# Two layers of a hybrid attention and mixture-of-experts trunk: the combine between the gate and up products, and small orders around norms, routing and first loads

## The chip, the cores and the metric

The kernel runs on one core of one Trainium2 chip. The metric is the time of one execution on the device in microseconds (us). Three runs of the kernel before took 1407.77, 1410.14 and 1412.21 us; the median is 1410.14 us.

## The reference, cut to what matters

256 tokens of width 1024 go through two layers; all of it is float32. In outline:

```
for l in range(2):
    mod = (silu(c) @ w_ada[l] + b_ada[l])            # six vectors of 1024
    sh1, sc1, gt1, sh2, sc2, gt2 = split(mod, 6)
    h = rms_norm(x, g_mix[l]) * (1 + sc1) + sh1
    z = h @ w_in[l]       # A: q, k, v (8 heads of 64) | B: q (8 heads), k, v (2 heads) | two gates
    x = x + gt1 * mixer(z)                            # two attentions, gated, one output projection
    h = rms_norm(x, g_ffn[l]) * (1 + sc2) + sh2
    p = softmax(h @ w_router)                         # 32 experts in 4 groups
    two experts of the best group per token, weights normalised
    for e in the two experts:
        y = (silu(h @ w_gate[e]) * (h @ w_up[e])) @ w_down[e]
        x = x + gt2 * weight * y
```

w_gate[e] and w_up[e] are 1024 x 512, w_down[e] is 512 x 1024: 2 MB each, 6 MB an expert, 192 MB a layer.

## The kernel before, in words

Five engines run hand-written streams and wait for each other by semaphores. SyncE (SP) issues nearly all the weight transfers in one fixed order (`weight_items`, `expert_items`), each 2 MB ("item") into one of nine buffers: seven in `ring`, two in `extra`; the two in `extra` hold other data outside the experts. SP may issue an item when the product that used the buffer before is done (`used`, `stream`).

**Start.** SP issues the first conditioning item ada(0), then x, the first constants (identity, ones), ada(1) to ada(3), the bias b_ada, and then the first piece of w_in. TensorE (PE) transposes x (L1402), multiplies ada(0) into bank 7 (L1454), sums the squares of x (`norm`, L1419), takes ada(1), holds its clock up with `keep_clock` (L1411; each call of n issues n // 4 products of 256 columns), spreads rstd over the partitions (L1428, "RB"), and takes ada(2) and ada(3). VectorE (DVE) copies the row (L999), PE turns it into columns (L1809, "AC"), DVE makes `mod` and `mscale` (L1030, L1037), ScalarE (ACT) modulates the eight chunks of hT (L776), and PE begins the z products (L1471), which wait for the chunks one by one.

**Mixer.** The z products go by kind: qa, ka, kb, qb, va; kb holds B's k and v and has 256 columns, the others 512. After each kind PE transposes the normed and rotated tiles of the kind before (`qk_T`, L1481), which DVE makes. Sixteen heads follow (`scores`, `probs_T`, `values`); gate products and the remaining conditioning items are laid between them (`filler`, `IN_HEADS`). A conditioning item is either multiplied directly (`DIRECT`, 8 products), or ACT or DVE first adds its two halves and PE takes the sum by 4 products; an item in `CARRIED` is added by DVE to the sum of the one before (L1006, L1017) and PE takes only the last of such a run.

**Routing.** `project_out` makes the new x by quarters of two chunks (L1579), DVE adds them to xT (L1185). `token_major` (L1602) transposes x to token-major tiles H2(q), ACT sums their squares (L782) and later scales them into h2 (L788). PE makes router logits, holds its clock (L1411), ranks the tokens ("POS", L1629 to L1632), one `keep_clock`, gathers the tokens of the first 128 slots ("XS", L1643), and makes "RANK" (L1649, L1650).

**Experts.** Expert e takes 64 slots of tokens. For e from 0 to 33, PE does: gate(e) (L1668, 16 products of 64 rows), for e < 6 a gather of further slots (L1657), up(e) (L1668), combine(e-2) (L1701: adds the weighted result of the expert before last to the accumulators in four banks), down(e-1) (L1689), and the transposes of the hidden rows of e (L1677, L1679). ACT and DVE make tanh, the two products and the copies in between (L907, L1301, L1303, L911, L1309), POOL copies the next expert's tokens (L708). The buffers of gate, up and down items are given back at the ends of the products that read them, and each goes to the item of the same sort three experts on.

## Time and profile before

| what | value |
| --- | --- |
| median of three runs | 1410.14 us |
| the profiled execution | 1409.89 us, of it 1408.0 us from first to last instruction |
| mean granted TensorE clock | 0.998 of full |
| late up items, longest transfer chains of the two layers | 39.29 and 37.97 us from issue to landing |
| PE busy | 1375.0 us (98%) |
| PEld (weight loads) busy | 858.1 us (61%) |
| DVE, ACT, POOL busy | 431.3, 212.9, 39.6 us |
| read from HBM | 507.85 MB, 361 GB/s over the span |

How to read it: all engines but PE are far from full; PE's busy share is near one since its products are pipelined and its record includes their drain. The stages of the trace are: start to 34 us, mixer of the first layer to 247 us, routing to 264 us, its experts to 713 us, the norm and mixer of the second layer to 934 us, routing to 951 us, experts to 1399 us, and the output.

### The profile page before, as it was taken

How to read it: one execution, taken by the hardware profiler on the slowest of the kernel's cores; microseconds unless marked ns; L12 is line 12 of the kernel's file. 1: busy time of each engine (PE TensorE's matmuls, PEld its weight loads, DVE VectorE, ACT ScalarE, POOL GpSimd, SP SyncE). 2: the span in 40 equal slices, each digit the busy share in tenths (PEclk: the TensorE clock that was granted, in tenths of full speed). 3: DMA queues.
4: the chain of work that ended last, by engine and by line, in shares of the span. 5: the costliest groups of instructions: out<-in, count | busy, mean ns of one | idle time of the engine just before them, and what ended most of it. 6: DMA issues, size and time to landing. Idle time of an engine off the chain costs nothing.

```text
span 1408.0 us, 21387 instructions
## 1 busy us (share of the span) xinstructions
PE 1375.0 (98%) x8896; PEld 858.1 (61%) x8896; DVE 431.3 (31%) x1190; ACT 212.9 (15%) x498; POOL 39.6 (3%) x70
## 2 busy tenths in 40 slices
PE   6999999999999999999999999999999999999997
PEld 4557789755555555555445677986555555555553
DVE  2577744511111111111147672242111111111112
ACT  2224310211000000000022333021110000000001
POOL 0000000000000000000000000000000000000000
PEclk9999999999999999999999999999999999999999
DMA  9946788699999999999997466538999999999995
GB/s 370 388 177 239 313 341 362 253 410 402 421 426 428 429 427 430 427 430 428 427 394 265 184 268 266 239 120 331 404 413 428 428 427 429 429 428 429 427 430 218
DMA packets 62591, 509.83 MB, mean 362 GB/s; under 512 B 7872, under 2 KB 10688, under 8 KB 31808
## 3 DMA queue, kind: packets, MB, share of 16 engines
q1 hardware_dynamic: 60224, 507.85, 87.6%
q10 hardware_dynamic: 2304, 1.10, 0.3%
q8 instruction: 44, 0.72, 0.2%
q14 instruction: 19, 0.16, 0.0%
HBM read 507.85 MB, written 1.05 MB: 361 GB/s over the span
## 4 chain that ended last, share of the span: by engine, by line
PE 85%; DMA 7%; DVE 4%; issue 2%; ACT 1%; SPq 0%; DVEq 0%; ACTq 0%
PE bank L1668 31%; PE bank L1689 15%; PE bank L1471 8%; PE bank L1701 8%; PE bank L1544 5%; PE bank L1579 4%; PE bank L1560 4%; DMA ring<-in_w_up_dram 3%; DMA extra<-in_w_up_dram 3%; DMA ring<-in_w_in_dram 2%; PE bank L1657 2%; PE bank L1677 1%; PE bank L1527 1%; PE bank L1509 1%; PE bank L1679 1%
## 5 line engine op out<-in xcount | busy, mean ns | idle before, releaser
L1668 PE MATMUL bank<-ring,hT 128*64 128x256 f32 x3296 | 389.6, 390 | 1.1 <-DMA ring<-in_w_up_dram 1.0
L1668 PEld LDWEIGHTS bank<-ring,hT 128*64 128x64 f32 x3296 | 235.7, 134 | 133.7 <-issue 9.8
L1301 DVE SCALAR_TENSOR_TENSOR work<-work,bank 128x256 f32<-128x256 f32 x64 | 26.9, 421 | 482.2 <-ACT work L907 482.2
L1689 PE MATMUL bank<-ring,work 128*64 128x512 f32 x688 | 157.1, 598 | 0.7 <-ACT work L911 0.7
L1701 PE MATMUL bank<-work,hT 64*128 64x256 f32 x1024 | 127.9, 389 | 2.0 <-DVE hT L1309 2.0
L1471 PE MATMUL bank<-ring,hT 128*128 128x512 f32 (+1 forms) x320 | 126.8, 555 | 0.8 <-DMA ring<-in_w_in_dram 0.8
L1309 DVE COPY hT<-bank 128x512 f32<-128x512 f32 x64 | 44.2, 691 | 258.0 <-PE bank L1689 258.0
L1701 PEld LDWEIGHTS bank<-work,hT 64*128 64x128 f32 x1024 | 93.6, 186 | 37.1 <-issue 24.3
L1544 PE MATMUL bank<-hT,ring 128*128 128x256 f32 x512 | 116.0, 380 | 0.0
L1544 PEld LDWEIGHTS bank<-hT,ring 128*128 128x128 f32 x512 | 94.8, 190 | 12.2 <-issue 0.7
L1689 PEld LDWEIGHTS bank<-ring,work 128*64 128x64 f32 x688 | 45.6, 136 | 88.5 <-issue 87.6
L1471 PEld LDWEIGHTS bank<-ring,hT 128*128 128x128 f32 x320 | 60.8, 192 | 62.8 <-issue 59.5
L911 ACT ACTIVATE work<-bank 128x512 f32<-128x512 f32 x64 | 38.2, 597 | 356.4 <-PE bank L1679 356.4
L907 ACT ACTIVATE work<-bank 128x256 f32<-128x256 f32 x64 | 24.5, 383 | 381.1 <-PE bank L1668 381.1
L1668 PE MATMUL bank<-extra,hT 128*64 128x256 f32 x672 | 80.0, 388 | 1.9 <-DMA extra<-in_w_up_dram 1.9
L1689 PE MATMUL bank<-extra,work 128*64 128x512 f32 x336 | 76.7, 598 | 0.7 <-ACT work L911 0.7
L1668 PEld LDWEIGHTS bank<-extra,hT 128*64 128x64 f32 x672 | 48.5, 134 | 29.6 <-DMA extra<-in_w_up_dram 2.9
L1579 PE MATMUL bank<-work,ring 128*128 128x256 f32 x256 | 62.9, 405 | 0.0
L1579 PEld LDWEIGHTS bank<-work,ring 128*128 128x128 f32 x256 | 61.9, 337 | 0.1
L708 POOL COPY hT<-work 128x512 f32 x62 | 38.1, 615 | 807.8 <-PE bank L1668 615.4
L1560 PE MATMUL bank<-work,ring 128*128 128x256 f32 x256 | 56.5, 380 | 0.0
L1560 PEld LDWEIGHTS bank<-work,ring 128*128 128x128 f32 x256 | 48.2, 190 | 8.0 <-issue 1.6
(188 smaller groups left out, 955.6 us busy)
## 6 DMA issues: line engine op xcount, KB each, us to landing
ring<-in_w_gate_dram SPq DMA_DIRECT2D x63, 2048.0 KB, 19.1
ring<-in_w_down_dram SPq DMA_DIRECT2D x43, 2048.0 KB, 21.0
ring<-in_w_up_dram SPq DMA_DIRECT2D x42, 2048.0 KB, 20.4
ring<-in_w_ada_dram SPq DMA_DIRECT2D x24, 2048.0 KB, 12.8
extra<-in_w_up_dram SPq DMA_DIRECT2D x22, 2048.0 KB, 20.4
extra<-in_w_down_dram SPq DMA_DIRECT2D x21, 2048.0 KB, 19.9
ring<-in_w_in_dram SPq DMA_DIRECT2D x16, 2048.0 KB, 17.6
ring<-in_w_out_dram SPq DMA_DIRECT2D x4, 2048.0 KB, 15.8
```

The source lines that it names most:

```text
L708: pool.tensor_copy(xblk[:, j], xs[:, :, bass.ds(first, W)]).then_inc(s_xb, 1)
L911: act.activation(hx[:, j], bank[HID][:, :], ACT.Copy).then_inc(s_ready, 1)
L1301: dve.scalar_tensor_tensor(th[:, j], th[:, j], 1.0, bank[GU + j][:, 0:256], ALU.add, ALU.mult).then_inc(s_swish, 1)
L1309: dve.tensor_copy(yb[:, j].rearrange("p (j q) -> p j q", j=4), bank[DOWN][:, :].rearrange("p (q j) -> p j q", j=4)).then_inc(s_copied, 1)
L1471: ins = pe.matmul(ps(g)[:, 0:n], hT[:, cc, t * P:(t + 1) * P], wt[:, cc, :], start=(cc == 0), stop=(cc == DC - 1))
L1544: ins = pe.matmul(ps(g)[:, (m % 2) * T:(m % 2 + 1) * T], wt[:, cc, (m % 4) * P:(m % 4 + 1) * P], hT[:, cc, :], start=(cc == 0), stop=(cc = ...
L1560: ins = pe.matmul(ps(g)[:, u * T:(u + 1) * T], wt[:, k, m * P:(m + 1) * P], yT[:, br, k, :], start=(k == 0), stop=(k == 3))
L1579: ins = pe.matmul(ps(g)[:, u * T:(u + 1) * T], wt[:, k, cc:D:DC], gth[:, 0, 4 * half + k, :], start=(half == 0 and u == 0 and k == 0), sto ...
L1657: ins = pe.matmul(dst[:, k * P:(k + 1) * P], h2[:, t, 4 * half + k, :], sel_s[:, t, part * P:(part + 1) * P], start=(t == 0), stop=(t == T ...
L1668: ins = pe.matmul(dst[64 * half:64 * half + 64, g * 256:g * 256 + 256], xb[:, cc, :], wv[:, cc, :, half, :], start=(cc == 0 and g == 0), s ...
L1689: ins = pe.matmul(bank[DOWN][64 * out_half:64 * out_half + 64, :], hx[:, j, v * P + 64 * half:v * P + 64 * half + 64], wv[:, m, :, out_hal ...
L1701: ins = pe.matmul(bank[ACC + cc // 2][:, (cc % 2) * T:(cc % 2 + 1) * T], yb[rows, j, k * P:(k + 1) * P], hx[rows, j, 2 * P:2 * P + T], sta ...
```

## The change

- **First loads.** x and the first constants are issued ahead of ada(0).
- **First norm.** `norm(0)` now stands before all four ada products; behind each of ada(0) to ada(2) stand six products of `keep_clock` (`WARM[3]` is 24), behind ada(3) two as before. In both layers three `keep_clock` products stand between the squares and RB.
- **Order of z kinds.** kb, qa, ka, qb, va.
- **Conditioning of the second layer.** ada(17) is no longer multiplied directly behind RB (two `keep_clock` products stand there); it is scaled and summed behind qb as ada(18) was, and ada(18) is carried by DVE in a head; 18 to 23 stand in heads 3 to 13 where 19 to 23 stood in heads 3 to 11.
- **Token-major tiles.** H2(2) now holds chunks 4 and 5 of both token tiles and H2(3) chunks 6 and 7; H2(2) is made inside the last quarter of the output projection. ACT sums and scales their halves by token tile: two ops of 256 columns where one of 512 stood. DVE adds the first four partial sums ahead of the last two.
- **Routing.** One `keep_clock` product less ahead of POS in each layer, none behind it, and RANK ahead of XS; the wait for the copied ranks moves to the second expert.
- **Experts.** combine(e-2) stands between gate(e) (and the gather, where there is one) and up(e), for e from 2 to 31.

```diff
-WARM = (12, 8, (58, 62), 4)
+WARM = (12, 8, (52, 56), 24)
-Z_KINDS = ["qa", "ka", "kb", "qb", "va"]
+Z_KINDS = ["kb", "qa", "ka", "qb", "va"]
-DIRECT = (0, 1, 2, 3, 16, 17)
-AFTER_Z = {0: {"qb": [4]}, 1: {"qb": [18]}}
-IN_HEADS = {0: dict(zip(range(3, NH, 2), range(5, 12))), 1: dict(zip(range(3, NH, 2), range(19, 24)))}
+DIRECT = (0, 1, 2, 3, 16)
+AFTER_Z = {0: {"qb": [4]}, 1: {"qb": [17]}}
+IN_HEADS = {0: dict(zip(range(3, NH, 2), range(5, 12))), 1: dict(zip(range(3, NH, 2), range(18, 24)))}
-CARRIED = (5, 6, 7, 9, 10, 11, 13, 14, 15, 19, 21, 22, 23)
+CARRIED = (5, 6, 7, 9, 10, 11, 13, 14, 15, 18, 19, 21, 22, 23)
...
-        items += [("ada", 16), ("ada", 17)] if l else []
+        items += [("ada", 16)] if l else []
...
-            stream(0)
             vector(IN_X)
             vector(IN_CON)
-            for n in range(1, 4):
+            for n in range(4):
                 stream(n)
...
-                act.activation(hT[:, 2 * q:2 * q + 2, :].rearrange("p c t -> p (c t)"), ps(g)[:, :], ACT.Square,
-                               scale=D ** -0.5, accum_out=sq_mean[:, q // 2, q % 2:q % 2 + 1]).then_inc(s_ssq, 1)
+                for t in (q,) if q < 2 else range(TT):
+                    n = 4 * P if q < 2 else 2 * P
+                    at = 0 if q < 2 else t * n
+                    act.activation(hT_flat[:, 512 * q + at:512 * q + at + n], ps(g)[:, at:at + n], ACT.Square,
+                                   scale=D ** -0.5, accum_out=sq_mean[:, max(q - 1, 0), t:t + 1]).then_inc(s_ssq, 1)
...
                 full_inc(ins, g)
-                ada(16 if l else 1)
-                keep_clock(l, WARM[l == 0])
+                if l:
+                    ada(16)
+                keep_clock(l, WARM[0])
                 g = ("RB", l)
...
                 if l:
-                    ada(17)
+                    keep_clock(l, WARM[1])
...
+                            if half == 1 and q == 3 and u == 0:
+                                token_major(l, 2)
...
-                            for n in (0, 1) if q == 2 else (2, 3):
+                            for n in (0, 1) if q == 2 else (3,):
                                 token_major(l, n)
...
-                keep_clock(l, WARM[3])
-                pe.wait_ge(s_h2, 4 * l + 4)
+                g = ("RANK", l)
+                begin(g)
+                pe.matmul(ps(g)[:, 0:2 * NE], upper, sel, start=True, stop=False, skip_group_check=True)
+                ins = pe.matmul(ps(g)[:, NE:2 * NE], ones, sel[:, 0:NE], start=False, stop=True, skip_group_check=True)
+                full_inc(ins, g)
+                pe.wait_ge(s_h2, 6 * l + 6)
...
+                        if e >= 2:
+                            pe.wait_ge(s_yc, n - 1)
+                            combine(j, s_cb, e == 2, False)
                         gate_up(1, weights("wu", e, more), bank[GU + j], xb, s_ud)
...
-                    if e >= 2:
+                    if e >= NE:
                         pe.wait_ge(s_yc, n - 1)
-                        if e == 2:
-                            pe.wait_ge(s_rank, l + 1)
-                        combine(j, s_last if e == NE + 1 else s_cb, e == 2, e == NE + 1)
+                        combine(j, s_last if e == NE + 1 else s_cb, False, e == NE + 1)
...
-            ada(0)
             norm(0)
-            for n in range(2, 4):
+            for n in range(4):
                 ada(n)
-
-            keep_clock(0, 8)
+                keep_clock(0, WARM[3] if n < 3 else 8)
```

PE at the start of the program, before: transposes of x, ada(0), squares, ada(1), two keep_clock products, RB, ada(2) and ada(3), keep_clock, AC.

```order
L1402 MATMUL bank<-con,work 128x128 x16
L1454 MATMUL bank<-ring,cond 32x512 x8
L1419 MATMUL bank<-con,hT 128x128 x16
L1454 MATMUL bank<-ring,cond 32x512 x8
L1411 MATMUL bank<-con 128x256 x2
L1428 MATMUL bank<-diag,con 128x128 x2
L1454 MATMUL bank<-ring,cond 32x512 x16
L1411 MATMUL bank<-con 128x256 x2
L1809 MATMUL bank<-con,adarow 64x2 x16
```

The same place in the changed kernel (L1410 transposes, L1427 squares, L1419 keep_clock, L1437 RB, L1463 ada):

```order
L1410 MATMUL bank<-con,work 128x128 x16
L1427 MATMUL bank<-con,hT 128x128 x16
L1419 MATMUL bank<-con 128x256 x3
L1437 MATMUL bank<-diag,con 128x128 x2
L1463 MATMUL bank<-ring,cond 32x512 x8
L1419 MATMUL bank<-con 128x256 x6
L1463 MATMUL bank<-ring,cond 32x512 x8
```

All four ada products now follow RB, and the last two rows repeat until ada(3), so that 18 keep_clock products stand between them.

PE in one expert (e = 6 of the first layer), before: gate, up, combine, down, transposes.

```order
L1668 MATMUL bank<-ring,hT 64x256 x16
L1668 MATMUL bank<-extra,hT 64x256 x16
L1701 MATMUL bank<-work,hT 128x256 x8
L1689 MATMUL bank<-extra,work 64x512 x8
L1677 MATMUL bank<-con,work 128x128 x2
L1679 MATMUL bank<-con,work 128x128 x2
```

The same expert in the changed kernel:

```order
L1677 MATMUL bank<-ring,hT 64x256 x16
L1710 MATMUL bank<-work,hT 128x256 x8
L1677 MATMUL bank<-extra,hT 64x256 x16
L1698 MATMUL bank<-extra,work 64x512 x8
L1686 MATMUL bank<-con,work 128x128 x2
L1688 MATMUL bank<-con,work 128x128 x2
```

The combine moved ahead of up; up and down now stand side by side.

PE in the routing of the first layer, before: keep_clock, POS, one keep_clock, XS, RANK, then gate(0).

```order
L1411 MATMUL bank<-con 128x256 x14
L1629 MATMUL bank<-work,con 128x64
L1630 MATMUL bank<-work,con 128x32
L1632 MATMUL bank<-work,con 128x64
L1411 MATMUL bank<-con 128x256
L1643 MATMUL bank<-work 128x128 x16
L1649 MATMUL bank<-work,con 128x64
L1650 MATMUL bank<-work,con 128x32
L1668 MATMUL bank<-extra,work 64x256 x16
```

The same place in the changed kernel:

```order
L1419 MATMUL bank<-con 128x256 x13
L1640 MATMUL bank<-work,con 128x64
L1641 MATMUL bank<-work,con 128x32
L1643 MATMUL bank<-work,con 128x64
L1648 MATMUL bank<-work,con 128x64
L1649 MATMUL bank<-work,con 128x32
L1658 MATMUL bank<-work 128x128 x16
L1677 MATMUL bank<-extra,work 64x256 x16
```

RANK moved ahead of XS, so gate(0) follows XS directly, and two keep_clock products are gone.

## Rows read from the trace of the kernel before

**Rows 1.** Chain that ended last, in order of time: start us, us, what

```profile
33.94 29.30 PE bank L1471 x64
...
655.89 39.29 DMA ring<-in_w_up_dram
...
723.56 27.66 PE bank L1471 x64
```

**Rows 2.** Busy time by stretch: start:end, length, engines, PEclk, DMA share, GB/s

```profile
10.00:16.00 6.00, 4.30 (x20) 3.48 (x24) 0.00 (x0) 2.39 (x4) 0.00 (x0) 1.00 1.02 428
...
34.00:37.00 3.00, 3.00 (x4) 1.41 (x5) 0.00 (x0) 2.69 (x6) 0.00 (x0) 0.50 1.05 385
...
360.00:640.00 280.00, 280.00 (x2072) 156.57 (x2072) 46.66 (x106) 20.20 (x41) 12.44 (x21) 1.00 1.01 428
```

**Rows 3.** DMA issues from 0 to 2 us: KB each, us from issue to landing

```profile
ring<-in_w_ada_dram SPq DMA_DIRECT2D x1, 2048.0 KB, 7.7
```

**Rows 4.** Timeline of the start: start us, us, engine, line, xrecords, idle before

```profile
11.70 3.65 PE L1402 MATMUL bank<-con,work 128*128 128x128 f32 x16 [11.70 <-DMA con<-in_const_dram]
...
16.01 2.56 ACT L769 ACTIVATE hT<-xT 128x256 f32<-128x256 f32 x8
...
17.80 3.84 PE L1419 MATMUL bank<-con,hT 128*128 128x128 f32 x32
...
25.41 3.64 PE L1454 MATMUL bank<-ring,cond 128*32 128x512 f32 x32
...
28.98 1.13 PE L1411 MATMUL bank<-con 128*128 128x256 f32 x4
```

**Rows 5.** Timeline, the modulation on ACT after the start

```profile
32.65 4.04 ACT L776 ACTIVATE hT<-hT,mod,mscale 128x256 f32<-128x256 f32 x8 [14.08 <-DVE mscale L1037]
```

**Rows 6.** Timeline of PE among the z kinds of the first layer

```profile
63.08 1.04 PE L1481 MATMUL bank<-con,work 128*128 128x128 f32 x8
63.96 7.07 PE L1471 MATMUL bank<-ring,hT 128*128 128x256 f32 x32
...
71.73 0.63 PE L1481 MATMUL bank<-con,work 128*128 128x128 f32 x4 [0.27 <-DVE work L1111]
```

**Rows 7.** Timeline, the modulation on ACT in the second layer

```profile
722.26 4.05 ACT L776 ACTIVATE hT<-hT,mod,mscale 128x256 f32<-128x256 f32 x8 [5.67 <-DVE hT L1054]
```

**Rows 8.** Waits of PE from 790 to 934 us: us in total, times, longest

```profile
PE bank L1527 <- ACT extra L843: 1.1, 2, 0.7
```

**Rows 9.** Timeline of the routing of the first layer

```profile
251.26 6.31 PE L1411 MATMUL bank<-con 128*128 128x256 f32 x28
...
259.88 3.81 PE L1643 MATMUL bank<-work 128*128 128x128 f32 x32 [1.21 <-DVE work L1249]
...
263.23 0.68 DVE L999 COPY adarow<-bank 128x512 f32<-128x512 f32 x1
...
264.28 2.04 PE L1668 MATMUL bank<-extra,work 128*64 128x256 f32 x16 [0.22 <-issue]
```

**Rows 10.** Timeline of one expert of the first layer on PE

```profile
634.87 3.85 PE L1668 MATMUL bank<-ring,hT 128*64 128x256 f32 x32
638.55 3.80 PE L1668 MATMUL bank<-extra,hT 128*64 128x256 f32 x32
642.28 2.00 PE L1701 MATMUL bank<-work,hT 64*128 64x256 f32 x16
644.21 3.65 PE L1689 MATMUL bank<-extra,work 128*64 128x512 f32 x16
```

**Rows 11.** Timeline of PE, the up products of the last two experts

```profile
680.54 3.84 PE L1668 MATMUL bank<-extra,hT 128*64 128x256 f32 x32 [0.96 <-DMA extra<-in_w_up_dram]
...
695.22 3.84 PE L1668 MATMUL bank<-ring,hT 128*64 128x256 f32 x32 [0.95 <-DMA ring<-in_w_up_dram]
```

**Rows 12.** Timeline of SP's issues behind the last gather

```profile
350.75 0.33 SPq L673 DMA_DIRECT2D ring<-in_w_down_dram  x1
355.26 0.33 SPq L673 DMA_DIRECT2D ring<-in_w_gate_dram  x1
```

More of the change, by code:

```diff
@@ L95 @@
 ADA = [(l, jp, cp) for l in range(DEPTH) for jp in range(3) for cp in range(4)]
-Z_KINDS = ["qa", "ka", "kb", "qb", "va"]
+Z_KINDS = ["kb", "qa", "ka", "qb", "va"]
 ZN = [(k, t) for k in Z_KINDS for t in range(TT)]
-QN = [(k, t) for k in ("qa", "ka", "kb", "qb") for t in range(TT)]
+QN = [(k, t) for k in Z_KINDS[:4] for t in range(TT)]
 ADA_BATCHES = len(ADA) // 4
@@ L243, in psum_groups @@
         g += [("LOGIT", l), ("POS", l)]
-        g += [("XS", l, c) for c in range(2)] + [("RANK", l)]
+        g += [("RANK", l)] + [("XS", l, c) for c in range(2)]
         g += [("MOE", l)]
@@ L318, in build @@
         rden = sb("rden", [P, 2, TT])
+        sq_sum = sb("sq_sum", [P, 4, TT])
         WORK = 11776
@@ L372, in build @@
         wr_bias = hs[:, 1, 0:NE]
-        sq_mean = den
+        sq_mean = sq_sum[:, 0:3, :]
         part_sum = hx_flat[:, 0:T]
@@ L519, in released @@
             if k == "H2":
-                return [(s_h2, 4 * l + r[1] + 1)]
+                return [(s_h2, 6 * l + (1, 2, 4, 6)[r[1]])]
             if k == "POS":
@@ L781, in token_squares @@
                 full_wait(act, g)
-                act.activation(hT[:, 2 * q:2 * q + 2, :].rearrange("p c t -> p (c t)"), ps(g)[:, :], ACT.Square,
-                               scale=D ** -0.5, accum_out=sq_mean[:, q // 2, q % 2:q % 2 + 1]).then_inc(s_ssq, 1)
+                for t in (q,) if q < 2 else range(TT):
[3 more added lines that the diff above has]
+                                   scale=D ** -0.5, accum_out=sq_mean[:, max(q - 1, 0), t:t + 1]).then_inc(s_ssq, 1)
             def h2_out(l, q):
                 g = ("H2", l, q)
-                act.activation(h2[:, q % 2, 4 * (q // 2):4 * (q // 2) + 4, :],
-                               ps(g)[:, :].rearrange("p (c n) -> p c n", c=4), ACT.Copy,
-                               scale=rstd[:, q % 2:q % 2 + 1]).then_inc(s_h2, 1)
+                for t in (q,) if q < 2 else range(TT):
+                    n = 4 if q < 2 else 2
+                    at = 0 if q < 2 else t * n * P
+                    first = 0 if q < 2 else 2 * q
+                    act.activation(h2[:, t, first:first + n, :], ps(g)[:, at:at + n * P].rearrange("p (c n) -> p c n", c=n),
+                                   ACT.Copy, scale=rstd[:, t:t + 1]).then_inc(s_h2, 1)
             def xs_out(l, src, part, half, s_ready):
@@ L1075, in token_rstd @@
             def token_rstd(l):
-                dve.wait_ge(s_ssq, 4 * (l + 1))
-                link(dve.scalar_tensor_tensor(nw[:, 0, 0:TT], sq_mean[:, 0, :], EPS, sq_mean[:, 1, :], ALU.add, ALU.add))
+                dve.wait_ge(s_ssq, 6 * l + 4)
+                link(dve.scalar_tensor_tensor(sq_sum[:, 3, :], sq_mean[:, 0, :], EPS, sq_mean[:, 1, :], ALU.add, ALU.add))
+                dve.wait_ge(s_ssq, 6 * l + 6)
+                link(dve.tensor_tensor(nw[:, 0, 0:TT], sq_sum[:, 3, :], sq_mean[:, 2, :], ALU.add))
                 inv_sqrt(TT)
@@ L1489, in scores @@
                 if h < HA:
-                    pe.wait_ge(s_qT, 8 * l + 4)
+                    pe.wait_ge(s_qT, 8 * l + 6)
                     q, k = qT["qa"][:, h // 2], kT["ka"][:, h // 2]
@@ L1599, in token_major @@
                 for n in range(4):
-                    t, cc = q % 2, 4 * (q // 2) + n
+                    t, cc = (q, n) if q < 2 else (n // 2, 2 * q + n % 2)
                     pe.wait_ge(s_x1, 8 * l + cc + 1)
@@ L1645, in route @@
                     full_inc(ins, g)
-                g = ("RANK", l)
-                begin(g)
-                pe.matmul(ps(g)[:, 0:2 * NE], upper, sel, start=True, stop=False, skip_group_check=True)
-                ins = pe.matmul(ps(g)[:, NE:2 * NE], ones, sel[:, 0:NE], start=False, stop=True, skip_group_check=True)
-                full_inc(ins, g)
             def gather(dst, part, half):
@@ L1731, in expert @@
                             pe.wait_ge(s_xb, n - l)
+                            if e == 1:
+                                pe.wait_ge(s_rank, l + 1)
                             xb = xblk[:, j]
```

## The prediction

> **What bounds the kernel now.** I read the chain that ended last first [rows 1]. It lies on PE nearly everywhere; the exceptions are waits for weights, above all one transfer of an up item late in each layer's experts (in the first, 39.29 us from issue to landing). So PE's order of work sets the time in the mixer and in routing, and late in the experts two bounds meet. The second view is the table of stretches [rows 2]: from 360 to 640 us PE is busy without a break and the DMA engines too, at 428 GB/s. The third is the timeline of one expert [rows 10]: gate takes 3.68 us (634.87 to 638.55), up 3.73, combine 1.93, down and the transposes the rest. The fourth is the end of the experts [rows 11]: up(30) and up(31) wait 0.96 and 0.95 us for their weights, and start 14.68 us apart. That is three items, so one item takes 4.89 us on the DMA engines.
>
> **Start, part one: the first loads.** ada(0) landed 7.7 us after its issue [rows 3]; less 4.89 that is a delay of 2.8 us. x is half an item (2.45 us), so issued first, at 0.8 us, it lands at 6.1, and the first constants (192 KB, 0.45 us) at 6.6. PE's transposes start at 6.65 in place of 11.70 [rows 4], 5.05 us sooner. ACT's squares start at 16.01, so at 11.0, and PE can take the first chunk some 0.4 us later: squares on PE from 11.4. Before, they stood behind ada(0) until 17.80. They take 3.84 us; from their end (21.64) to the end of RB (25.41, where ada begins) it is 3.77 us. So RB ends at 19.0, not at 25.41.
>
> **Part two: the ada products.** Two of them took 25.41 to 28.98, 1.75 us each with hardly a wait. Four take 7.0 us. A keep_clock product takes 6.31 / 14 = 0.45 us [rows 9], six 2.7 us, three times six 8.1 us. ada(3) ends at 19.0 + 15.1 = 34.1 us in place of 28.98: **5.1 us later**. The 18 products would be hidden only if the items landed late. But the bytes up to ada(3) are the same as before: ada(0) landed at 8.5, x and constants take 2.9, three items 14.7, so ada(3) is there at about 26, when PE in the new order is still between ada(1) and ada(2). From ada(3) on nothing changes up to ACT's modulation, 32.65 [rows 5], now 37.75. The first z product follows one chunk (0.5 us) later, at 38.3; before it started at 33.94 [rows 1], 0.8 us after its chunk, since its weights were late. Now kb comes first, half an item, and is there. **+4.35 us.**
>
> **Part three: what z gives back.** qa and ka took 29.30 us in the first layer and 27.66 in the second [rows 1]: the clock granted from 34 to 37 us was 0.50, the level of 1.2 GHz [rows 2], after a stretch of PE with narrow ada and AC products. With 18 wide products more ahead of it I take it that the clock stays up: -1.6. kb has only 16 products in 7.07 us [rows 6]; the eight of its first tile (3.5 us) are now paced by ACT's eight chunks in 4.04 us: +0.6. The wait of the transposes of ka, 0.27 us [rows 6], goes, as a kind of 13.7 us stands between each kind and its transposes: -0.3. **Sum of the start: +4.35 - 1.6 + 0.6 - 0.3 = +3.0 us.** Bounds of it: -0.8 + 0.6 - 1.6 - 0.3 = -2.1 if the products of keep_clock were all hidden, and +4.65 if the clock falls as before.
>
> **Second layer's norm.** ada(17) stood between RB and z, which started at 723.56 [rows 1]. ACT's first chunk starts at 722.26 [rows 7], so z can start at 722.8; two keep_clock products end by then. -0.7, pacing of kb +0.6, transposes of ka -0.3: **-0.4 us**. In the heads DVE carries one item more, but items move by one head. PE waited twice there, 1.1 us in all [rows 8], at heads 5 and 9, where an item is carried; ada(20), which ACT scales, moves to head 5. One wait goes: **-0.5 us**, between 0 and -1.1, or +0.5 for a new wait at head 13.
>
> **Token-major tiles.** Four transposes (0.5 us) move ahead of the last eight output products, so the last x chunks come 0.5 us later, but behind them stand four transposes and half the squares. DVE has one small op more. I take +0.1 a layer, **+0.2 us**; bounds -0.4 and +0.6 a layer. ACT's additional ops end long before XS.
>
> **Routing.** In the first layer PE ran its 14 keep_clock products until POS; one less lets POS start with its selection, 0.3 us sooner. RANK falls into the 1.21 us that PE waited ahead of XS [rows 9]. gate(0), at 264.28, could follow XS, which ends at 263.69, but it also waits for DVE's copy of the conditioning row, which ends at 263.91. So 0.35 + 0.3 = 0.65 us; in the second layer there is no such copy, and the 0.6 us from XS to gate(0) go. **-1.2 us.**
>
> **Experts.** PE's work per expert is the same, and between the copy of a down result and its combine the transposes and gate (3.68 us) still stand. The hidden transposes lose the combine as cover for one short op on ACT and two on DVE, but keep down. What changes is when buffers come free. At the last gather expert, e = 5, up's buffer is released first, and combine and down (1.93 + 3.58 = 5.51 us, [rows 10]) later down(4)'s, at 350.75; the next, gate(6)'s, 4.51 us behind that [rows 12]. An item takes 4.89, so the DMA engines last run dry ahead of the release at 350.75, and from there on they set every landing. With the combine ahead of up, the up item is released 1.93 us later, at 347.17 in place of 345.24, and the queue behind it reaches the item of 350.75 at 352.06: all later landings move by +1.3 us. At the end: gate(31) lands at 695.22 - 4.89 + 1.3 = 691.6, gate and combine take 5.61, up 3.73: 701.0. Its down weights land at 695.22 + 4.89 + 1.3 = 701.4, and down starts there. Before: 695.22 + 3.73 + 1.93 = 700.9. **+0.5 us a layer, +1.0.** The wait that the combine now fills is given back by the landings. Bounds: if the landings don't move, gate(31) starts as before and the 0.95 us go: -0.95 a layer; if they move by more, each microsecond shows in full.
>
> **Sum:** +3.0 - 0.4 - 0.5 + 0.2 - 1.2 + 1.0 = **+2.1 us**, against the profiled execution's 1409.89 (span 1408.0 and 1.9 around it). That execution is 0.25 below the median of 1410.14; against the median, **1412.2 us**.
>
> **Rivals.**
>
> *A, the clock at the start; this one ends slower.* PE now works 3.65 us on transposes, stands for a microsecond, and goes to the squares. The 16 transposes took 0.228 us each [rows 4], later ones 0.13 [rows 6], although the granted clock from 10 to 16 us reads 1.00 [rows 2]. So PE was slow when it began. Before, ada(0) followed without a gap and the squares ran at full pace (0.12 a record); now the squares may meet the slow array: 32 x (0.228 - 0.12) = +3.5 us at most, all on the path. And the fall at 34 us may stay: +1.6. From +2.1 us of these on, the kernel is slower by over 0.3%; at most the time is 1417.3. For it: PE is idle more than before between 10 and 19 us. Against: the slow stretch ended about 5 us after PE's first work, and PE's first work is 5 us sooner.
> The Trainium skill (TensorE: Matmul & The Clock Gate, "What's actually happening") says that the throttled clock is the default and that activity releases it. The durations agree with that, the figure of the granted clock ahead of 16 us does not; by that rule this rival's time would stand, 1412.2 + 3.5 = 1415.7 at the full price.
>
> *B, landings don't move.* The 1.3 us rest on PE's releases and on a steady 4.89 us. If the bandwidth takes up the slack, each layer gains 0.95 where I have +0.5: 2.1 - 2.9 = -0.8, 1409.3 us. For it: the backlog that PE meets at the end is only 0.95 us deep, and a change of the bandwidth by a third of a per cent over 340 us is as large. Against: the release of 350.75 is the latest of the row by 0.6 us only, so one that comes 1.93 us later must show.
>
> *C, the keep_clock products are hidden,* since PE waits for the items anyway: the start then gives -2.1 and not +3.0, 1407.1 us, and together with B 1404.2, faster. For it: six products and an ada (4.45 us) fit almost exactly between two items (4.89). Against: norm(0) ends at 19.0, when two of the items are landed; only an end of it near 12 us would hide them.
>
> **How the numbers follow.** What a measurement here can tell from no change is about 0.3%, 4.2 us. Forecast 0.42 (1412.2, same); A 0.26 (0.24 of it slower); B alone 0.16 (same); C 0.16, of which 0.11 with B's gain (faster). So faster 0.11, same 0.65, slower 0.24. The range from 1405.5 to 1416.5 leaves out C with B, and A at nearly its full price.
>
> **What would show it.** In the changed profile: x's transposes at about 6.7 us; ada(3) ending near 34 and the first z product near 38, its first 16 products in 7.5 us with the granted clock at 1.00; squares in about 3.9 us (A: up to 7); z of the second layer 0.7 us behind ACT's first chunk; gate(0) directly behind XS; and at the end of each layer a wait of gate(31) or down(30) for weights where up(31) waited. The prediction is wrong if z starts before 34 us, if PE waits nowhere for weights late in the experts, or if an expert's period on PE leaves 13.5 us.

## The result, and the profile after

The changed kernel took 1416.82 us (median of six, 1415.95 to 1421.19), the kernel before 1410.63 on the same chip: ratio 1.0049, 95% interval 1.0033 to 1.0065, so 6.2 us slower by the medians. The forecast was +2.1 us and 1412.2, with 1416.5 as the upper end: the direction of the sum was right, the size not, and the time lies just outside the range. The profiled execution is the slowest of the six, 1421.19 us (span 1419.4); the other five took 1415.95 to 1417.24. What its trace shows beyond the median has to be told apart, and a second trace of the same start is used for it below.

The start on PE in the changed kernel (timeline: start us, us, engine, line, records, idle before), which answers to [rows 4]:

```profile
6.69 3.65 PE L1410 MATMUL bank<-con,work 128*128 128x128 f32 x16 [6.69 <-DMA con<-in_const_dram]
11.47 5.37 PE L1427 MATMUL bank<-con,hT 128*128 128x128 f32 x32 [1.13 <-ACT hT L769]
...
19.96 0.71 PE L1437 MATMUL bank<-diag,con 128*128 128x128 f32 x4 [1.82 <-DVE diag L1055]
20.60 2.78 PE L1463 MATMUL bank<-ring,cond 128*32 128x512 f32 x16
23.31 3.65 PE L1419 MATMUL bank<-con 128*128 128x256 f32 x12
26.89 1.92 PE L1463 MATMUL bank<-ring,cond 128*32 128x512 f32 x16
...
36.17 1.92 PE L1463 MATMUL bank<-ring,cond 128*32 128x512 f32 x16
38.02 1.13 PE L1419 MATMUL bank<-con 128*128 128x256 f32 x4
```

PE's transposes start at 6.69 us (forecast 6.65) and ACT's squares, which PE's wait for, at 11.00. From there this execution is slower than forecast: squares 5.37 us (forecast 3.84), ada(0) 2.78 in place of 1.92, ada(3) over at 38.0 (forecast 34.1). The table of stretches (start:end, length, busy time of PE, PEld, DVE, ACT, POOL, then PEclk, DMA share, GB/s) has the clock, which answers to [rows 2]:

```profile
22.00:24.00 2.00, 2.00 (x10) 0.61 (x3) 1.44 (x5) 0.00 (x0) 0.00 (x0) 0.50 1.04 434
42.00:44.00 2.00, 1.88 (x6) 1.32 (x5) 0.00 (x0) 2.00 (x5) 0.00 (x0) 0.50 1.05 398
955.00:957.00 2.00, 0.49 (x3) 0.52 (x4) 1.81 (x9) 0.00 (x0) 0.00 (x0) 0.95 0.01 4
957.00:959.00 2.00, 2.00 (x12) 2.00 (x11) 1.86 (x11) 0.00 (x0) 0.00 (x0) 0.50 0.00 0
```

Ahead of the output, PE's clock is at its lower level, 1.2 GHz, three times: behind the idle stretch at 18 to 20 us, at the first z products, and at XS of the second layer. The slow squares were a fourth: their records follow each other at 0.213 us until 14.6 us and at 0.112 from 14.8, and 0.213 is the pace of squares at a granted clock of 0.50 elsewhere (in the experiment with the new start alone, from 724.6 to 726.6 us). The table reads 1.00 there all the same, but the first entry of the clock in this trace begins at 14.70 us, and ahead of it the 1.00 is no measurement. In all fourteen traces of this study the first entry, at 10.5 to 16.7 us, falls where PE's pace rises; for the kernel before that is 16.69, so the 1.00 that the prediction read from 10 to 16 us says nothing either. The first z block of the chain started at 33.94 [rows 1]; now (chain of waits):

```profile
42.44 22.35 PE bank L1480 x64
...
733.14 21.24 PE bank L1480 x64
```

Something that the forecast has no term for stands in the second layer's norm. In its squares PE is idle for 2.39 us, and no engine or DMA is named as what ended that. First the squares before, then three lines of the changed kernel:

```profile
714.00 3.81 PE L1419 MATMUL bank<-con,hT 128*128 128x128 f32 x32 [0.26 <-ACT hT L769]
```

```profile
721.58 1.80 PE L1427 MATMUL bank<-con,hT 128*128 128x128 f32 x14 [0.26 <-ACT hT L769]
725.77 2.17 PE L1427 MATMUL bank<-con,hT 128*128 128x128 f32 x18 [2.39 <-issue]
727.87 1.92 PE L1463 MATMUL bank<-ring,cond 128*32 128x512 f32 x16
```

Routing of the first layer, then XS of the second:

```profile
266.06 0.36 PE L1649 MATMUL bank<-work,con 128*128 128x32 f32 x2
267.89 3.81 PE L1658 MATMUL bank<-work 128*128 128x128 f32 x32 [1.47 <-DVE work L1257]
272.44 2.94 PE L1677 MATMUL bank<-extra,work 128*64 128x256 f32 x24 [0.74 <-DVE adarow L1005]
...
956.51 5.44 PE L1658 MATMUL bank<-work 128*128 128x128 f32 x32 [1.60 <-DVE work L1257]
```

RANK moved into the wait ahead of XS as planned, but gate(0) now waits 0.74 us for DVE's copy of the conditioning row, and the second layer's XS takes 5.44 us at the low clock (3.81 before). The experts' end, which answers to [rows 11] (timeline of PE), and SP's issues, which answer to [rows 12]:

```profile
683.94 3.85 PE L1677 MATMUL bank<-ring,hT 128*64 128x256 f32 x32 [0.56 <-DMA ring<-in_w_gate_dram]
...
693.82 3.65 PE L1698 MATMUL bank<-extra,work 128*64 128x512 f32 x16 [0.32 <-DMA extra<-in_w_down_dram]
...
698.72 3.84 PE L1677 MATMUL bank<-ring,hT 128*64 128x256 f32 x32 [0.66 <-DMA ring<-in_w_gate_dram]
...
708.50 3.65 PE L1698 MATMUL bank<-ring,work 128*64 128x512 f32 x16 [0.24 <-DMA ring<-in_w_down_dram]
```

```profile
354.87 0.33 SPq L673 DMA_DIRECT2D ring<-in_w_up_dram  x1
358.30 0.33 SPq L673 DMA_DIRECT2D ring<-in_w_down_dram  x1
```

The 1.91 us that up(30) and up(31) waited are gone, and 1.78 us of waits stand ahead of gate and down instead. The up item is released 3.43 us ahead of the down item, where it was 5.51 before (345.24 and 350.75): the combine, 1.93 us, now stands ahead of up's release.

### The profile page after: what moved, and what is told of

Same layout as the page of the kernel before. It is cut to its first block, busy times and chain, and to the rows that moved or that the text cites. A ratio compares the mean times of both kernels' runs of the same rounds, so it can differ in the third digit from the quotient of the medians.

```text
span 1419.4 us, 21441 instructions
## 1 busy us (share of the span) xinstructions
PE 1384.5 (98%) x8914; PEld 858.1 (60%) x8914; DVE 437.1 (31%) x1194; ACT 214.5 (15%) x510; POOL 39.7 (3%) x70
## 4 chain that ended last, share of the span: by engine, by line
PE 88%; DMA 6%; DVE 3%; issue 2%; ACT 1%; SPq 0%; ACTq 0%; DVEq 0%
PE bank L1677 31%; PE bank L1698 15%; PE bank L1480 9%; PE bank L1710 8%; PE bank L1553 6%; PE bank L1588 4%; PE bank L1569 4%; DMA ring<-in_w_down_dram 3%; DMA extra<-in_w_down_dram 3%; PE bank L1666 2%; PE bank L1686 1%; PE bank L1536 1%; PE bank L1518 1%; PE bank L1419 1%; PE bank L1507 1%
## 5 line engine op out<-in xcount | busy, mean ns | idle before, releaser
L1677 PE MATMUL bank<-ring,hT 128*64 128x256 f32 x3296 | 396.3, 391 | 2.4 <-DMA ring<-in_w_gate_dram 2.4
L1677 PEld LDWEIGHTS bank<-ring,hT 128*64 128x64 f32 x3296 | 223.9, 134 | 150.2 <-issue 24.4
L1698 PEld LDWEIGHTS bank<-ring,work 128*64 128x64 f32 x688 | 49.2, 136 | 83.1 <-issue 76.1
L1677 PEld LDWEIGHTS bank<-extra,hT 128*64 128x64 f32 x672 | 45.4, 134 | 32.1 <-issue 6.6
```

The lines of the kernel that those rows point to most:

```text
L1677: ins = pe.matmul(dst[64 * half:64 * half + 64, g * 256:g * 256 + 256], xb[:, cc, :], wv[:, cc, :, half, :], start=(cc == 0 and g == 0), s ...
L1698: ins = pe.matmul(bank[DOWN][64 * out_half:64 * out_half + 64, :], hx[:, j, v * P + 64 * half:v * P + 64 * half + 64], wv[:, m, :, out_hal ...
```

## The experiments

Each kernel was timed together with the kernel before, on the same chip, and each ratio is to that one: its median was 1410.52 us for the first four experiments, 1409.65 for the next four and 1411.23 for the last four. "Keep_clock products" are below the products that do no work but hold PE's clock up. Four theories were tried. **S**: the new start costs the time. **E**: the combine does. **C**: one keep_clock product less ahead of XS does. **I**: the idle 2.39 us hang on where PE's instructions lie.

**Old start in the changed kernel.** SP and PE start as before; all else as changed.

```diff
+            stream(0)
             vector(IN_X)
...
-            for n in range(4):
+            for n in range(1, 4):
                 stream(n)
...
-                if l:
-                    ada(16)
-                keep_clock(l, WARM[0])
+                ada(16 if l else 1)
+                keep_clock(l, WARM[l == 0])
```

> The changed kernel with the old start alone: ada(0) issued ahead of x, ada(0) ahead of the squares, ada(1) between squares and RB, no keep_clock products between the ada products. Theory S (the start carries the loss: first z product at 42.44 us against 33.94): z starts near 34, the time falls by about 8 us from the changed kernel's, to 1408 to 1410, level with before or just below it. Theory E (the combine's place carries it): the time falls by less than 3 us, to 1414 or more.

Measured: 1409.44 us, ratio 0.9993 (0.9983 to 1.0003). By the ratios, 7.9 us of the changed kernel's time go with the start. And the idle 2.39 us in the second layer, 700 us later, are gone too: z follows the first square by 9.01 us, not 11.56.

**Old place of the combine in the changed kernel.**

```diff
-                        if e >= 2:
-                            pe.wait_ge(s_yc, n - 1)
-                            combine(j, s_cb, e == 2, False)
                         gate_up(1, weights("wu", e, more), bank[GU + j], xb, s_ud)
...
-                    if e >= NE:
+                    if e >= 2:
```

> The changed kernel with the combine back behind up. Theory S: within 1.5 us of the changed kernel (1416 to 1418); the waits for weights late in the experts go back to up(29) to up(31), 0.3 to 1.0 us each. Theory E: 3 us or more below it, 1413 or less. The prediction had the combine's move at +0.5 us a layer, so -1.0 here; the profile of the changed kernel has first gate to last combine of the first layer 0.6 us shorter than before, which would be +0.6 a layer here.

Measured: 1417.67 us, 1.0056 (1.0043 to 1.0069), not to be told from the changed kernel. The late waits go back to up, 0.6 and 1.0 us.

**New start alone in the kernel before** (the edit of the first experiment reversed, with 24 columns' worth of keep_clock behind each of three ada items).

```diff
-            ada(0)
             norm(0)
-            for n in range(2, 4):
+            for n in range(4):
                 ada(n)
+                keep_clock(0, 24 if n < 3 else 8)
```

> The kernel before with the new start alone (x and constants first, norm ahead of all ada products, 24 behind each of the first three; qa still first). Theory S: +7 to +9 us over before, 1418 or so, first z product near 42. Theory E: within 2 us of before. The slow stretch of the clock at the first z product stays (0.50) if narrow products ahead of it bring it about, and goes if the 18 wide ones prevent it.

Measured: 1420.71 us, 1.0080 (1.0066 to 1.0094), 10.2 us above the kernel before by the medians, more than the 7 to 9 expected. Its trace has the idle time too, 2.82 us, and there it costs more than itself: behind it the granted clock fell (0.61 from 724 to 726 us, 0.53 from 726 to 728), the other 11 squares took 3.74 us, and z began 14.07 us behind the first square. The 18 wide products did not keep the clock up at z either: it reads 0.56 from 38 to 41 us.

**New place of the combine alone in the kernel before** (the edit of the second experiment reversed).

```diff
+                        if e >= 2:
+                            pe.wait_ge(s_yc, n - 1)
+                            if e == 2:
+                                pe.wait_ge(s_rank, l + 1)
+                            combine(j, s_cb, e == 2, False)
```

> The kernel before with the combine between gate and up alone. By the prediction's sum +0.5 us a layer, 1411.6; by the changed kernel's profile -0.6 a layer, 1409.4; by theory E +3 us or more. In each case PE's late waits go to gate(30), gate(31) and down, and the up item behind the last gather is issued 1.9 us later than before.

Measured: 1411.0 us, 1.0005 (0.9995 to 1.0014). The waits move from up to gate and down here too: theory E falls, and theory S stands. What in the start costs so much is the next question.

**No keep_clock products between the ada products.**

```diff
-WARM = (12, 8, (52, 56), 24)
+WARM = (12, 8, (52, 56), 0)
```

> The change without the 18 keep_clock products behind ada(0), ada(1) and ada(2). Theory K (those products lie on PE's path, as no landing holds PE there): they took 9.4 us in the changed kernel (3.65 + 2.86 + 2.86), so ada(3) ends up to 9.4 us sooner, at about 29 us instead of 38.1, some of it given back because narrow products let the granted clock fall and z then runs for longer at 0.50; z starts at 34 to 35.5 and the kernel takes 1409 to 1412 us. Rival L (the landings of the ada items set the end): ada(3) can't end before its weights are there, 27 to 28 us, plus its product; then the gain is nearly as large, but waits for the ring show ahead of ada(2) and ada(3). Rival N (z was held by something else, ACT's modulation or the weights of kb): z still starts near 42 us and the time stays 1417. The stall of 2.4 us inside the second layer's squares: if it hangs on where PE's instructions lie, 18 instructions fewer move it or make it vanish; if it hangs on x being loaded first, it stays.

Measured: 1411.2 us, 1.0010 (1.0001 to 1.0019). That is 5.5 us less than the changed kernel by the ratios. The products were on the path: z starts at 34.21, not at 42.44. ada(3) now waits 0.40 us for its weights, which are there at 27.9 and not at the 26 of the prediction; rival L is thus true of the last 0.4 us alone, rival N falls. The idle time in the second layer is gone, with x still loaded first:

```profile
712.39 3.81 PE L1427 MATMUL bank<-con,hT 128*128 128x128 f32 x32 [0.27 <-ACT hT L769]
716.13 1.92 PE L1463 MATMUL bank<-ring,cond 128*32 128x512 f32 x16
```

The profiled execution of this kernel is its fastest (1408.07, of 1408.07 to 1414.25), so its marks flatter it by 3 us. How the 5.5 us divide between the start and the idle time can't be read from the medians.

**Routing's old keep_clock products in the changed kernel.**

```diff
-WARM = (12, 8, (52, 56), 24)
+WARM = (12, 8, (58, 62), 24)
...
+                keep_clock(l, 4)
                 pe.wait_ge(s_h2, 6 * l + 6)
```

> The change with routing's keep_clock products as before it: 58 and 62 columns' worth in place of 52 and 56 behind RT, and one product ahead of XS. In the changed kernel the second layer's XS took 5.44 us at a granted clock of 0.50, 3.81 before. Theory C (one product less between the selection and XS lets the clock fall): XS takes 3.8 again, gate(0) follows it, and the kernel gains 1.6 us less 0.5 for the products: 1415 to 1416. Rival: the fall comes from RANK's place ahead of XS or from the clock's own phase (the kernel before with only the new start shows 5.44 too): XS stays at 5.4 and the time at 1417 or 0.5 more.

Measured: 1417.43 us, 1.0057 (1.0043 to 1.0070): no gain. Its trace, of an execution of 1416.55 us, is worth more than its verdict, since up to the first layer's routing it runs the changed kernel's code, and here at full pace from the squares on:

```profile
11.70 3.84 PE L1427 MATMUL bank<-con,hT 128*128 128x128 f32 x32 [1.14 <-ACT hT L769]
...
19.30 1.92 PE L1463 MATMUL bank<-ring,cond 128*32 128x512 f32 x16
21.16 2.86 PE L1419 MATMUL bank<-con 128*128 128x256 f32 x12
...
33.23 1.92 PE L1463 MATMUL bank<-ring,cond 128*32 128x512 f32 x16
...
39.50 0.67 PE L1480 MATMUL bank<-ring,hT 128*128 128x256 f32 x2 [0.21 <-ACT hT L776]
```

The same code takes 3.84 us for the squares in one execution and 5.37 in another, so slow squares don't belong to every run. Of the seven traces of kernels that are alike up to the squares, three have 3.84 us and four 5.32 to 6.01.

**Old start and routing's old products.** The edits of the first and the last experiment together.

```diff
-WARM = (12, 8, (52, 56), 24)
+WARM = (12, 8, (58, 62), 24)
...
+            stream(0)
             vector(IN_X)
```

> The change with the old start and routing's old keep_clock products. With the old start alone it took 1409.4 us, and the second layer's XS 6.68 us, all of it at 0.50. Theory C: XS takes 3.8 and the time is about 1407, 0.2% below the kernel before: the best of all. Rival: the fall has another cause, and the time stays 1409.5.

Measured: 1408.95 us, 0.9991 (0.9982 to 1.0000). XS of the second layer took 5.44 us all the same, so theory C, that the missing product decides it, falls. Of all fourteen traces of this study, eight have routing's old products, and XS took 3.81 us in five of them and 5.44 in three; six have fewer, and it took 3.81 in two and 5.36 to 6.68 in four. What decides it isn't settled.

**Clock kept ahead of the squares, nothing between the ada products.**

```diff
-WARM = (12, 8, (52, 56), 24)
+WARM = (12, 8, (58, 62), 0)
...
+                keep_clock(l, 4)
...
+            keep_clock(0, 20)
             norm(0)
```

> The change with five keep_clock products between the transposes of x and the squares, none between the ada products, and routing's as before it. Theory S (the squares ran slow because PE stood for 1.1 us ahead of them): they take 3.8 us instead of 5.4 and ada(0) 1.9 instead of 2.8, z starts 2 us sooner than without these five products, and the time is 1407 to 1410. Rival W (PE is slow because its whole work was too short until then, whatever stands in the gap): squares still take over 5 us, start later by what the five products take beyond the gap, and the time is that of the version without products between the ada products, or above it.

Measured: 1410.95 us, 1.0006 (0.9997 to 1.0015).

```profile
10.19 2.48 PE L1419 MATMUL bank<-con 128*128 128x256 f32 x10
12.51 3.73 PE L1427 MATMUL bank<-con,hT 128*128 128x128 f32 x32
...
28.28 1.92 PE L1463 MATMUL bank<-ring,cond 128*32 128x512 f32 x16 [1.21 <-DMA ring<-in_w_ada_dram]
```

The squares ran at full pace, but started a microsecond later, and what was won went into the wait of ada(3), 1.21 us, for its weights. With the products out of the way the landings are the next bound of the start (ada(3)'s weights are there at 28.3), and neither kernel that loads x first without them is faster than the kernel before.

**Short products: as many instructions, hardly their time.**

```diff
-                keep_clock(0, WARM[3] if n < 3 else 8)
+                if n < 3:
+                    keep_clock(0, WARM[3], 2)
+                else:
+                    keep_clock(0, 8)
```

> The change with its 18 keep_clock products behind ada(0) to ada(2) cut from 256 columns to 2 each: PE has as many instructions as in the changed kernel, but hardly their time (18 x 0.13 to 0.2 us = 2.3 to 3.6 us). Theory I (the 2.4 us in which PE stands in the second layer's squares, ended by nothing that the trace shows, hang on how many PE instructions lie ahead of them: the piece of program that PE reads after it skips the overflow rounds is there 4.15 us after the first square, and PE reaches its start after 5 to 7 products in the kernels that have the 18, later in the others): the stall comes back, 2.4 to 2.8 us, and the second layer's z starts 11.5 to 12 us behind the first square; the time is 1413 to 1415, against 1411.2 without any products there. Rival M (it hangs on how long the start takes, on PE's clock, or on the order of loads): no stall, 9.0 us from the first square to z, time 1411 to 1412.

Measured: 1415.35 us, 1.0033 (1.0022 to 1.0044), and the idle time is back, at the same record as in the changed kernel (the squares behind it are slow because the clock fell there too, 0.63 from 721 to 723 us):

```profile
716.37 1.80 PE L1427 MATMUL bank<-con,hT 128*128 128x128 f32 x14 [0.26 <-ACT hT L769]
720.56 3.14 PE L1427 MATMUL bank<-con,hT 128*128 128x128 f32 x18 [2.39 <-issue]
```

**Twelve products of 384 columns for eighteen of 256:** the same columns, six instructions fewer.

```diff
+                    keep_clock(0, 16, 3 * P)
```

> The change with twelve products of 384 columns in place of its eighteen of 256: the same columns and the same time at the start, six instructions fewer. Theory I: PE reaches the new piece six products of the squares later, 13 products (3.1 us) after the first square instead of 7 (1.8), and it is there at 4.15: the stall is 1.0 us or somewhat less in place of 2.4, and the kernel gains 1.4 us: 1415.4. Rival M: the stall stays at 2.4 to 2.8, the time at 1416.8, or the stall is gone altogether.

Measured: 1415.77 us, 1.0035 (1.0022 to 1.0049). The ratio is 0.14% below the changed kernel's, within the two intervals, but the trace decides:

```profile
719.53 3.14 PE L1427 MATMUL bank<-con,hT 128*128 128x128 f32 x26 [0.26 <-ACT hT L769]
723.73 0.83 PE L1427 MATMUL bank<-con,hT 128*128 128x128 f32 x6 [1.06 <-issue]
```

Each product of the squares leaves two records. In the changed kernel PE stops after 7 products (14 records), here, with six instructions fewer ahead, after 13, and it stands 1.06 us in place of 2.39. In both it goes on 4.2 us after the first square (725.77 - 721.58; 723.73 - 719.53). The place where PE stops moves one for one with the instructions ahead of it; the moment at which it can go on does not.

**18 short products in the kernel before.**

```diff
+            keep_clock(0, 72, 2)
             keep_clock(0, 8)
```

> The kernel before with 18 products of 2 columns behind ada(3), nothing else changed. They take 2.3 to 3.6 us at the start, on the path. Theory I: with 18 instructions more, as the changed start has 17 more, the stall of 2.4 to 2.9 us shows in the second layer's squares here too, though x is loaded as before: 1414.5 to 1416.5. Rival M: no stall, and only their own time: 1412 to 1413.5.

Measured: 1416.67 us, 1.0048 (1.0036 to 1.0061). They cost more than expected at the start (7.01 us with the two wide ones behind them, PE at a slow clock), and the stall appears in a kernel that changed nothing else:

```profile
718.15 1.58 PE L1419 MATMUL bank<-con,hT 128*128 128x128 f32 x12 [0.26 <-ACT hT L769]
722.06 2.50 PE L1419 MATMUL bank<-con,hT 128*128 128x128 f32 x20 [2.33 <-issue]
```

So the stall does not need x first. Nor does the time of the start set it: the changed kernel, the one with the old combine and the one with short products all stop behind 7 products, though their first squares are 7.6, 3.8 and 2.4 us later than before, and the one with twelve wide products, 5.5 us later, stops behind 13. It comes at the full clock (routing's old products) as well. Theory I stands, rival M falls: it is the number of PE's instructions ahead. What the stall costs is read from traces; no pair of timings isolates it.

**Old start, old routing products, old combine.** The changed kernel's orders of z, norms and RANK alone.

```diff
-            combine(j, s_cb, e == 2, False)
...
+            stream(0)
```

> The change with the old start, routing's old keep_clock products and the combine back behind up: what is left is the order of z, of the norms and of RANK. Theory E (the combine's new place costs nothing that shows, 0 to 0.9 us): 1408 to 1409, as the version with the combine between the products (1408.95). Rival (the combine's place gains what the up weights made PE wait, 0.95 us a layer): 1410.5 to 1411.

Measured: 1407.79 us, 0.9979 (0.9971 to 0.9988) against 1411.23 for the kernel before on that chip. This is the best version: 0.21% below the kernel before, with an interval that leaves out 1, but less than the 0.3% that counts here, and 0.7% below the changed kernel by the ratios. z of the first layer starts at 33.28 and that of the second 9.01 us behind the first square (before: 33.94 and 9.49). Three pairs differ in the combine's place alone: its new place costs 0.05% in the kernel before, gains 0.07% in the changed kernel, and costs 0.12% here. That is 0.1% or so, with a sign that isn't settled.

## Why the prediction was wrong

How far PE was behind the kernel before at eight marks (difference of the starts in the timelines, us), forecast by the terms, in the changed kernel's trace, and in the trace with routing's old products, whose start is the same code, at full pace from the squares on, and whose 1416.55 us lie 0.3 from the changed kernel's median:

| mark | forecast | changed, 1421.19 us | same start, 1416.55 us |
|---|---|---|---|
| first z product | +4.35 | +8.50 | +5.56 |
| heads, layer 1 | +3.0 | +7.91 | +3.87 |
| gate(0), layer 1 | +2.45 | +8.16 | +4.36 |
| first square, layer 2 | +2.95 | +7.58 | +4.13 |
| first z product, layer 2 | +2.25 | +9.65 | +6.54 |
| heads, layer 2 | +2.55 | +9.52 | +6.42 |
| gate(0), layer 2 | +1.55 | +10.96 | +6.23 |
| last combine | +2.05 | +11.24 | +6.71 |

- **Start, +3.0.** The mechanism was right: loads of x first bring PE's work 5 us forward, and 18 products and the ada items behind it take more than that back. The size was 0.9 short in the 1416.55 us trace. Up to the first z product it was 1.2: ada(0) began at 19.30, not 19.0; an ada item took 1.86 us (19.30 to 21.16), not 1.75 (the prediction's own rows give 1.79), and six products 2.79, not 2.7, in all 0.7; and z came 0.2 later behind ada(3). Then z gave back 1.7 (5.56 to 3.87) where -1.6 + 0.6 - 0.3 = -1.3 stood.
- **Rival A, the clock.** In the changed kernel's own trace it happened: squares 5.37 us, +1.5 of the +3.5 at most; from ada(0) to ada(1) 6.29 us in place of 4.65, +1.6; and the fall at z, which made z 1.1 us longer. At the heads this trace is 4.0 us behind the other trace of the same code (7.91 to 3.87); 3.1 of them are left at the heads of the second layer, and XS at the low clock brings it to 4.5 at the last combine. So it is no cost of every run but a spread between runs. The term of -1.6 for a clock that stays up at z is no rule either: with the wide products ahead, the clock fell there in three traces (the changed kernel, the old combine, the new start alone) and not in two. That it held in the trace nearest to the median was luck. The rule of the Trainium skill quoted there (the throttled clock is the default and activity releases it) agrees with where the granted clock fell, behind stretches with PE idle or on narrow products, and with the slow transposes and squares ahead of the first entry of the clock (14.70 us here, 10.66 in the other trace); the same code met both outcomes.
- **The step that failed: the second layer's norm, -0.4.** From the first square to z the two traces of the table take 11.56 and 11.90 us, 2.1 and 2.4 more than before (9.49), not 0.7 less. The trace without the stall has 9.01, -0.5, so the term itself was nearly right and another, +2.6 to +2.9, was missing: PE stands in the middle of the squares, by the count of instructions below for want of its own program. From z to the heads it was -0.1 and not +0.3. The prediction counted what the keep_clock products take, and not that they are also 18 instructions, which push a boundary of the program under the squares that follow the skipped overflow rounds.
- **Routing, -1.2.** It gave nothing. In the first layer, from the first router product (256.08; 247.84 before) to gate(0) the gain was 0.08 us, since DVE's copy of the conditioning row moved along: the prediction took its end as fixed by DVE's earlier work. In the second layer it was +1.5 in the changed kernel's trace, for XS at 0.50, and -0.15 in the other, with its keep_clock products back, and in the trace without products in the start, whose XS ran at full pace. There gate(0) follows the start of XS after 3.74 us in place of 4.11: 0.4 gained, not 0.6; and XS starts 0.2 later behind the first router product, since it waits for DVE's selection (1.61 us, 1.40 before).
- **Heads, -0.5.** One of two waits went, 0.84 us are left of 1.1 [rows 8]; from the first head to the branches' product 82.58 us after 82.94: -0.4. Near the forecast. **Token-major, +0.2:** from there to routing +0.3 a layer (63.54 after 63.21, and 63.43 after 63.11), within its bounds; PE waits 0.67 us there for DVE's last chunk, 0.36 before.
- **Experts, +1.0.** That the wait would go from up to gate and down, and that the combine would gain nothing by filling it, was right: 1.91 us of waits became 1.78. From gate(0) to the end of the experts it was -0.6 and +0.3 us, in the other trace -0.2 and +0.5, not +0.5 and +0.5. In the first layer the landings hardly moved: down(31)'s weights were there at 708.50, 8.4 us later than the 700.1 of before (an estimate, 695.22 + 4.89), while gate(0) was 8.2 later; 1.3 more were forecast. The premise of rival B, that they don't move, came near in that layer, but its gain of 0.95 a layer isn't there: with the combine in its old place and all else changed the same stretches were -0.8 and -0.1, so what differs here isn't the combine's. **Rival C** falls: without the products z starts at 34.21 us, with them at 39.50 in the 1416.55 us trace.

The sum for the 1416.55 us trace: 2.1, plus 2.9 for the stall, 1.2 for routing, 0.9 for the start and 0.4 for the token-major tiles, less 0.8 for the experts, makes 6.7, which is what this trace and the profiled one of before differ by; the medians differ by 6.2. So the largest error is the stall, then routing, then the start.

## What to carry to other kernels

An operation put in to keep the clock is work on the path wherever the engine isn't waiting: before placing it, look for the wait that it is to fill. Instructions have a place as well as a time: behind a piece of program that was skipped, PE stood here for up to 2.8 us, and 11 to 19 instructions more, 700 us ahead, brought that about. A wait whose end is put down to issue, which stays at the same moment after the skip while the record before it moves, is its mark. And where the granted clock differs between executions, read two traces of the same code before a rate is called a cost of the change.

## What the runs showed of the hardware

The stall is the unexpected thing. Seven of the fourteen traces have it as idle time of 1.06 to 2.82 us, and in each the record at which PE stops follows from a count of instructions. Against the kernel before, the new start has 19 products more (18 and one behind the first squares), routing of the first layer in the changed kernel two fewer:

| kernels | PE instructions more | products of the squares until PE stops | goes on after the first square, us |
|---|---|---|---|
| new start alone; changed with old routing products | 19 | 5, 5 | 4.18, 4.09 |
| before with 18 short products | 18 | 6 | 3.91 |
| changed; old combine; short products | 17 | 7, 7, 7 | 4.19, 4.17, 4.19 |
| twelve wide products | 11 | 13 | 4.20 |

The two middle columns always add up to 24. In the kernel before the boundary would thus lie behind the 16 squares, where PE arrives after the 3.9 to 4.2 us are over, and nothing shows; for the other kernels without the stall, too, the count puts it behind 24 to 26 products. The one between bears the count out: with the clock kept ahead of the squares there are 6 instructions more, so PE should stop behind 18 products, the 16 squares and 2 of ada(16). Its weight loads (engine PEld, two records for a product) do pause there, behind 4 records, where 8 stand together in the kernel without keep_clock products in its start, shown below it:

```profile
717.44 0.14 PEld L1463 LDWEIGHTS bank<-ring,cond 128*32 128x32 f32 x4
...
717.88 0.14 PEld L1463 LDWEIGHTS bank<-ring,cond 128*32 128x32 f32 x6 [0.29 <-issue]
```

```profile
716.13 0.16 PEld L1463 LDWEIGHTS bank<-ring,cond 128*32 128x32 f32 x8
```

PE goes on at 717.88, 4.18 us after its first square (713.70), and ada(16) takes 2.35 us in place of 1.92.

Close to PE's stop the trace has a transfer on a queue of its own kind. Transfers from 723.2 to 723.6 us in the changed kernel (queue, kind: packets, MB, share):

```profile
q8 instruction: 1, 0.02, 17.6%
```

The same single transfer starts 1.4 to 1.7 us after the first square in all fourteen traces (in the kernel before at 715.6, the first square at 714.00). Where PE stalls it goes on 2.5 to 2.6 us after the transfer's start each time; in the kernel before with 18 short products the transfer is 0.2 us early (1.42 us after the first square) and so is the end of the stall (3.91). Over a run there are 44 of them with 0.72 MB, 16 KB each. The Trainium skill (Advanced Engine Details and Errata, "ISA Cache") has an engine hold its instructions in lines of 16 KB, 256 instructions; the size of the transfers agrees. That the transfer brings the awaited next line fits its time, its size and the shift by six, but no run moved the transfer itself, so this last link is argued, not shown.
